# Another order of the work beside the scores and the second keys of a differential attention

### What does this kernel compute?

```python
def adaln_params(cond, w_mod, b_mod):
    m = jax.nn.silu(cond) @ w_mod + b_mod          # 1024 x 6144, per layer
    return jnp.split(m, N_MOD, axis=-1)

hx, hc = modulate(x, sh1, sc1), modulate(h_ctx, csh1, csc1)    # 256 + 256 tokens
k_c, v_c = project_kv(hc, w_qkv)
q_l = apply_rope(project_q(hx, w_qkv), cos, sin)
k_l, v_l = project_kv(hx, w_qkv);  k_l = apply_rope(k_l, cos, sin)
k_all, v_all = concat([k_c, k_l]), concat([v_c, v_l])          # 512 keys

def diff_softmax_mix(q, k, v, lam):                # 8 heads, two maps m of 64 each
    s = jnp.einsum('bqhmd,bkhmd->bhmqk', q * (HEAD_DIM ** -0.5), k)
    p = jax.nn.softmax(s, axis=-1)
    a = p[:, :, 0] - lam * p[:, :, 1]
    return jnp.einsum('bhqk,bkhe->bqhe', a, v)
```

### Which lines change?

In the first attention, for both groups of heads: VectorE makes the low part of the panel after the values (the next keys', or the output projection's first) after the mix of unit 4 instead of unit 0; the four modulation products stand at units 3 and 4 and, two of them, behind unit 7's minima, instead of at units 2 to 5. TensorE waits for a value panel by halves instead of as a whole. ScalarE takes the last unit's exponentials ahead of the next panel's high part. Beside the second keys, the turned probabilities, the value products and the two modulation sums come at other blocks, and the copies on ScalarE and VectorE follow that order.

```diff
--- before.py
+++ after.py
@@ -1060,11 +1060,14 @@
 
                 key = ("qkv", 4 + hg, kg)
                 if tt == 0:
-                    held["v"] = panel(key)
+                    held["v"] = panel(key, whole=False)
                 if kg == 0:
                     take(("V", hg, tt), "dense")
                 bank = psum[where[("V", hg, tt)][0]]
                 for c in range(PK):
+                    if tt == 0 and c % 2 == 0:
+                        wait_hi(pe, panel_at[key], c // 2)
+                        wait_lo(pe, panel_at[key], c // 2)
                     ins = product(bank, token_tile(hcT, kg * PK + c, tt), [x[:, c, :] for x in held["v"]],
                                   kg == 0 and c == 0, kg == 1 and c == PK - 1)
                 if kg == 1:
@@ -1152,20 +1155,18 @@
 
             def second_keys_and_queries():
 
+                values_after = {3: (0, 1), 5: (2, 3), 6: (4, 5)}
+                turns_after = {2: (0, 1), 4: (2, 3), 5: (4, 5), 7: (6, 7)}
+                sums_after = {3: 2, 6: 3}
                 for i in range(8):
                     keys(1, i // 4, i % 4)
-                    if i == 1:
-                        mod_sums(2)
-                    if i % 2 == 1:
-                        turn_probs(i - 1)
-                        turn_probs(i)
-                    elif i:
-                        values(i - 2)
-                        values(i - 1)
-                    if i == 5:
-                        mod_sums(3)
-                    if i == 7:
-                        mod_columns(3)
+                    for u in values_after.get(i, ()):
+                        values(u)
+                    if i in sums_after:
+                        mod_sums(sums_after[i])
+                    for u in turns_after.get(i, ()):
+                        turn_probs(u)
+                mod_columns(3)
                 queries(1, 0)
                 values(6)
                 values(7)
@@ -1686,8 +1687,8 @@
                 value_copy(hg, 2)
                 value_copy(hg, 3)
                 exps(8 * hg + 6)
+                exps(8 * hg + 7)
                 split_to(first + 3)
-                exps(8 * hg + 7)
 
             split_to(3)
             for h in range(3):
@@ -1703,19 +1704,21 @@
             act.wait_ge(srow_done, 1)
             act.dma_start(scratch, srow[:, :].unsqueeze(1).broadcast_to([REL_HEADS, P, SROW])).then_inc(srow_stored, 16)
             scores_out(0)
-            for u in range(4):
-                probs_copy(u)
+            probs_copy(0)
+            probs_copy(1)
+            key_copy(4)
+            probs_copy(2)
+            probs_copy(3)
             split_to(8)
-            key_copy(4)
+            key_copy(5)
             squares(0)
             probs_copy(4)
             probs_copy(5)
-            key_copy(5)
             swap_rows("K", 2)
             key_copy(6)
+            key_copy(7)
             probs_copy(6)
             probs_copy(7)
-            key_copy(7)
             split_to(10)
             swap_rows("K", 3)
             squares(1)
@@ -2256,12 +2259,13 @@
                         turn_pair("Q", 2 * hg + 1)
                         split_to(first + 1)
                     combine(8 * hg + u - 1)
-                    if u == 1:
+                    if u in (3, 4):
+                        mod_product(m, [u - 3])
+                    if u == 5:
                         split_to(first + 2)
-                    if 2 <= u <= 5:
-                        mod_product(m, [u - 2])
                     if hg == 1 and u == 6:
                         o_lows(0)
+                mod_product(m, [2, 3])
                 split_to(first + 3)
                 combine(8 * hg + 7)
 
@@ -2275,8 +2279,8 @@
             mod_finish(2)
             mod_product(2)
             mod_product(3)
+            mod_rows_copy(3)
             split_to(8)
-            mod_rows_copy(3)
             head_var(0)
             head_norm(0)
             mod_product(4)
```

### What does the profiler show before the change?

How to read it: one execution, slowest core, us unless ns; L and a number is a source line. 1 busy time by engine, 2 the same in 40 slices (tenths; PEclk the granted TensorE clock), 3 DMA queues, 4 the chain that set the end, 5 groups by cost and what they waited for, 6 DMA issues and landing times.

```text
span 1112.0 us, 15860 instructions
## 1 busy us (share of the span) xinstructions
PE 1079.3 (97%) x6155; PEld 897.8 (81%) x6155; DVE 825.3 (74%) x1285; ACT 566.5 (51%) x874; POOL 114.2 (10%) x99
## 2 busy tenths in 40 slices
PE   4999999999999999999999999999999999999998
PEld 2785786888888888988888898877777788888887
DVE  2678789899999898988664777588664867676743
ACT  1475456564544434454443565757565445545532
POOL 0000000000000025000000002236554000000000
PEclk9998999999999999999999999999999999999999
DMA  9988872868979775867755466534333445656552
GB/s 340 358 295 188 314 266 98 321 203 283 324 266 335 271 263 191 296 226 253 246 189 190 129 206 196 166 99 149 114 115 114 152 155 162 189 186 188 187 196 102
DMA packets 145019, 236.83 MB, mean 213 GB/s; under 512 B 4901, under 2 KB 86322, under 8 KB 144690
## 3 DMA queue, kind: packets, MB, share of 16 engines
q1 hardware_dynamic: 138128, 221.12, 59.1%
q10 hardware_dynamic: 6818, 14.71, 4.4%
HBM read 229.26 MB, written 6.55 MB: 212 GB/s over the span
## 4 chain that ended last, share of the span: by engine, by line
PE 75%; DVE 12%; ACT 4%; DMA 4%; issue 3%; POOL 2%; ACTq 1%; SPq 0%; DVEq 0%; POOLq 0%
PE bank L701 72%; DVE ring_lo L1980 3%; DMA ring<-in_ffn_w_in 3%; PE bank L843 3%; DVE modacc L2109 1%; ACT w_hi L1532 1%; DVE small L2199 1%; ACT aux L1635 1%; POOL ring_lo L2949 1%; ACTq L1566 1%; DMA big<-in_ln_b 0%; DVE y_tok L2416 0%; POOL x_tok L2992 0%; DVE small L2318 0%; POOL x_tok L2985 0%
## 5 line engine op out<-in xcount | busy, mean ns | idle before, releaser
L1980 DVE TENSOR_TENSOR ring_lo<-ring,w_hi 128x1024 fp32r<-128x1024 f32 (+4 forms) x290 | 337.8, 1199 | 132.3 <-ACT w_hi L1532 132.0
L1532 ACT ACTIVATE w_hi<-ring 128x1024 fp32r<-128x1024 f32 (+3 forms) x312 | 314.1, 1039 | 239.2 <-PE bank L701 207.3
L701 PE MATMUL bank<-h,w_hi 128*128 128x512 f32 (+1 forms) x1152 | 276.9, 376 | 1.2 <-ACT tmp L1764 1.0
L701 PEld LDWEIGHTS bank<-h,w_hi 128*128 128x128 f32 x1152 | 191.9, 189 | 30.8 <-issue 3.0
L701 PE MATMUL bank<-w_hi,h 128*128 128x512 f32 (+4 forms) x640 | 192.1, 385 | 2.5 <-ACT big L1835 1.8
L701 PEld LDWEIGHTS bank<-h,ring_lo 128*128 128x128 f32 x1056 | 151.1, 190 | 15.0
L701 PE MATMUL bank<-h,ring_lo 128*128 128x256 f32 x1056 | 155.7, 282 | 0.0
L701 PEld LDWEIGHTS bank<-w_hi,h 128*128 128x128 f32 x640 | 119.7, 190 | 26.4 <-issue 4.4
L701 PE MATMUL bank<-ring_lo,h 128*128 128x512 f32 (+4 forms) x320 | 115.0, 381 | 0.0
L701 PE MATMUL bank<-w_hi,ff_hi 128*128 128x512 f32 x264 | 103.2, 391 | 0.0
L701 PE MATMUL bank<-ring_lo,ff_hi 128*128 128x512 f32 x264 | 102.7, 389 | 0.0
(11 more groups left out here) (277 smaller groups left out, 1345.8 us busy)
## 6 DMA issues: line engine op xcount, KB each, us to landing
aux<-in_w_mod SPq DMA_DIRECT2D x24, 2048.0 KB, 9.6
ring<-in_ffn_w_in SPq DMA_DIRECT2D x88, 512.0 KB, 5.2
ring<-in_w_in SPq DMA_DIRECT2D x24, 1024.0 KB, 5.0
ring<-in_ffn_w_out SPq DMA_DIRECT2D x22, 1024.0 KB, 5.2
ring<-in_w_ffn_in SPq DMA_DIRECT2D x44, 512.0 KB, 4.5
ring<-in_attn_w_qkv SPq DMA_DIRECT2D x12, 1024.0 KB, 14.5
ring<-in_w_ffn_out SPq DMA_DIRECT2D x11, 1024.0 KB, 5.0
bias_rows<-srow ACTq DMA_DIRECT2D x1, 5376.0 KB
```

What stands on the lines that cost most here:

```text
L701: return nc.tensor.matmul(o, l, r, start=start, stop=stop, **kw)
L1532: nc.scalar.activation(half_of(i, 0, half), raw_half(i, half), ACT.Copy).then_inc(w_hi, 1)
L1980: V.tensor_tensor(half_of(i, 1, half), raw_half(i, half), half_of(i, 0, half).bitcast(F32), ALU.subtract).then_inc(w_lo, 1)
```

### How fast was the old version?

| | before |
|---|---|
| time, median of 3 runs | 1114.47 us (1113.66 to 1114.65) |
| span of the profiled execution | 1112.0 us |
| TensorE matmul busy | 1079.3 us (97%) |
| VectorE busy | 825.3 us (74%) |
| ScalarE busy | 566.5 us (51%) |
| GpSimd busy | 114.2 us (10%) |
| mean granted TensorE clock | 0.995 of full speed |
| moved by DMA | 236.83 MB, mean 213 GB/s |

### What was predicted before the run?

TensorE was taken to bound the kernel: of 1.74 + 3.4 = 5.1 us gained up to the second keys, 3 us would last, so 1114.5 - 3 = 1111.5 us, range 1107.5 to 1115.5.

### What happened to the run time?

New time over old: 1.0032, so close to no change.

The changed kernel takes 1116.57 us (median of 13 runs, 1115.12 to 1120.45) where the kernel before takes 1114.34 us beside it (13 runs, 1109.9 to 1114.75): a ratio of 1.0032, 95% interval 1.0022 to 1.0042, slower by 0.3%. (The ratios in this document are those on record for the two sets of runs; the two medians alone give 1.0020.) The profiled execution of the changed kernel took 1118.07 us itself, with a span of 1116.3 us, so it is one of the longer ones; its totals (TensorE 1080.8 us, VectorE 825.7 us, 236.83 MB) differ from those of before by less than 0.2%.

What follows compares the result with a forecast made beforehand.

Steps and rivals of the forecast that it cites:

- The wait before the scores goes, and the slow clock behind it: Unit 5's scores: 1.74 us wait and 3.4 us of slow clock go, gaining 5.1 us up to the second keys.
- VectorE lets only some 3 us of it reach the second group's scores: Second group's scores: VectorE, regaining only 3.57 us idle, lets 3 us arrive; TensorE waits there for the other 2.
- Later stages follow TensorE as before: After the second group's scores: later stages follow TensorE as before, so the 3 us gained give 1111.5 us.
- The strongest way to a slower time: Wait ahead of second scores drops clock (3.4 us), later modulation product delays a panel's load: about 1117 us; slower 0.16.

### Why was the prediction wrong?

The forecast was 3 us faster, 1111.5 us; measured are 1116.57 us, 0.3% slower than before. Most of it held, and the last step failed. (A unit is the scores of one head and 128 queries: VectorE takes their minima, ScalarE their exponentials. A weight panel is loaded and then split into a high part by ScalarE and a low part by VectorE before TensorE can use it.)

**The wait before the scores goes, and the slow clock behind it: right.** TensorE had lost 1.74 us at the scores of unit 5, and 3.4 us to a granted clock of 0.57 over the next 8 us. With the panel's low part and one modulation product moved behind the minima that the scores wait for, both are gone. The second keys start 6.5 us earlier; 5.1 were forecast. The matmuls from the scores of unit 4 to the second keys take 9.7 us where they took 15.6, so beside the wait the clock had cost 4.1 us, and another 0.6 us come from a wait for a value panel's low part (86.17 us) that the forecast left out. How much the clock costs was one execution's luck: in a kernel with the same lists up to the second group's scores, the same 1.74 us wait left a clock of 0.79, and, counted from the first query block, the second keys started only 4.9 us later than in the changed kernel.

**VectorE lets only some 3 us of it reach the second group's scores: right, with 2.2 us in the profiled executions.** No work of VectorE went away; it got back its 3.57 us of idle time ahead of unit 6. TensorE now waits 3.14 us for it. The forecast put that wait at the scores; it came just ahead of them, at the modulation columns, whose rows VectorE copies after turning the keys. With the copy moved ahead the wait was 3.92 us at the scores, ended by VectorE's turned queries, and the kernel took 1117.17 us, no better: it is VectorE's load, as the forecast said. (One reading was off and changes nothing: the 1.35 us before the first minima are not what two units' scores take; those took 1.99 us.) The clock averaged 0.91 from 150 to 170 us, and even so the attention handed over a lead of 2.1 us.

**"Later stages follow TensorE as before": this step failed, and it decides the outcome.** The change puts half of the second group's modulation product behind unit 7's minima, so it ends at 195.1 instead of 188.7 us. A load of modulation weights waits for that product, in one queue with the weight panels, so it goes out 6.4 us later and the queue stands still until then; from then on 6 MB of that queue follow each other without a gap and the next modulation load takes 18.9 us instead of 8.8. A feed-forward panel that had landed at 226.9 us, 0.2 us before ScalarE came for it, now holds ScalarE until 228.1 us. ScalarE's copies of the feed-forward's inputs stand behind that, TensorE waits 2.58 us for them, and its clock averages 0.77 over the 15 us around that wait, at which the first 32 matmuls take 2.6 us longer in the profiled execution. The main cause of the slower time is this late panel. Deferring that product alone, in the kernel before, made it 0.41% slower (0.29 to 0.54%; 1119.38 us against 1113.74). With the changed kernel's engines left as they are and only the loads in another order, panels first, the wait and the low clock were gone and the kernel took 1112.66 us, 0.11% faster than before (0.01 to 0.21%; 1113.74 us).

**The strongest way to a slower time was named, and given too little.** The forecast had a later product delaying a panel's load, at about 1117 us, but as an addition to a clock that falls at the second scores, and with 16% for any slower time. That its 1117 us lie near the measured 1116.57 us is in part luck: the attention kept a lead of 2.1 us, and the late panel alone cost 5.1 us (2.5 waiting, 2.6 by the clock after it), where the forecast had put 3.4 of the 5.5 us between 1111.5 and 1117 on a clock that falls at the second scores. What was missing was a look at the queue itself. The load that waits for the product is issued within 0.1 us of the product's end in the kernel before (188.7 and 188.74 us), so a delay of the product is passed on whole (6.4 us both), and the feed-forward's panel had 0.2 us to spare.

**What the gain was worth.** With the second group's products back in their old places the kernel took 1114.23 us, a ratio of 1.0002 to before: the panel landed at 227.5 us, and the lead ended in a 1.26 us wait of ScalarE. Only with the panels ahead of the modulation loads did the lead of 2.1 us pass into the feed-forward. There another 0.7 us went into a wait that grew from 1.0 to 1.7 us, whose cause wasn't tried; the 1.3 us that are left in its trace agree with the 1.1 us between the medians.

The Trainium skill, "DMA: Bandwidth & Descriptors", section "Anatomy of one DMA — SWDGE (gpsimd) path", says that a semaphore wait of a DMA happens on the issuing sequencer, before dispatch. The trace agrees: the queue issues nothing between 170 and 195.1 us, and then three loads within 1 us. The same page, section "Issuing engines are not separate DMA queues", says that all loads share the same 16 DMA engines whoever starts them. That fits too: the pooling table of 1,024 KB that ScalarE's queue loads landed after 9.9 us before and after 12.1 us in the changed kernel.

### What carries over to other kernels?

When work is moved later on an engine, list what else waits for its end, above all loads: here a load that waited for a product held those behind it in its queue, and the price fell due far from the edit, 35 us later. Before counting on a gain, look at each engine's next wait downstream and how much the last-landing transfer has to spare; here, with 0.2 us of slack, a stage that came earlier gained nothing. Order a queue by when its data are needed, so that a load with a late condition stands behind those that are due first.

### What was not expected of the hardware?

The same wait cost different amounts of clock. The changed kernel, the one with the product back and the one with the panels ahead are alike in every engine's list up to about 170 us and wait 3.13 to 3.14 us at the modulation columns; the clock from 150 to 170 us averaged 0.91, 0.83 and 0.91, and the second group's scores start 96.8, 98.1 and 96.9 us after the first query block, 1.3 us of difference for no difference in the lists. The kernel before and the one with the late products alone are alike in the same way up to those scores: after the same 1.74 us wait the clock from 95 to 103 us averaged 0.57 in one and 0.79 in the other. Nor did every wait bring a fall: after the 1.5 us wait at the feed-forward in the kernel with the product back the clock stayed at 1.00, after 2.4 to 3.0 us in three others it fell. What separates the two wasn't tried.

The Trainium skill, "TensorE: Matmul & The Clock Gate", Part 1, lists two states of the clock gate, 1.2 and 2.4 GHz; by that a mean such as 0.91 is a mixture of both. The trace of before agrees: in the slow stretch after 98 us the matmuls of 512 columns start 0.43 us apart, at full clock 0.23 us.
